# Two decoder blocks on one core: four buffers for rounded weights, casts three units ahead, and three units begun at a feed-forward start

## The chip, the cores and the metric

One core of a Trainium2 chip runs the whole program. Its engines: TensorE (matrix products), VectorE, ScalarE, GpSimd (POOL) and SyncE (SP), which here only starts loads. The metric is device time in microseconds (us), lower is better: 3300.0 as the median of three runs before the change.

## The reference, cut to what matters

Two blocks run one after the other over 256 tokens of width 1024. The first has two layers of attention and an expert layer each; the change leaves their computation alone. The second has two layers, each a feed-forward stage, a hybrid attention stage and another feed-forward stage:

```python
def swiglu(h, w_gate, w_up, w_down):              # D_FF = 2816
    return (jax.nn.silu(h @ w_gate) * (h @ w_up)) @ w_down

def hybrid_mixer(h, w_in, b_in, w_out, sinks, group_gain, rel_bias):
    proj = h @ w_in + b_in
    qa, ka, va, qb, kb, vb = jnp.split(proj, IN_SPLITS, axis=-1)
...
    ya = swa_attention(qa, ka, va, sinks, rel_bias[:, :SWA_Q_HEADS])
    yb = moba_attention(qb, kb, vb, rel_bias[:, SWA_Q_HEADS:])
    y = jnp.concatenate([rmsnorm(ya, group_gain[:SWA_WIDTH]),
                         rmsnorm(yb, group_gain[SWA_WIDTH:])], axis=-1)
    return y @ w_out

for l in range(DEPTH):                            # DEPTH = 2
    mod = (c_act @ ada_w[l] + ada_b[l])[:, None, :]
...
    h = rmsnorm(x, norm_pre[l, 0]) * (1.0 + sc1) + sh1
    x = x + 0.5 * g1 * rmsnorm(swiglu(h, ...), norm_post[l, 0])
    h = rmsnorm(x, norm_pre[l, 1]) * (1.0 + sc2) + sh2
    x = x + g2 * rmsnorm(hybrid_mixer(h, ...), norm_post[l, 1])
    h = rmsnorm(x, norm_pre[l, 2]) * (1.0 + sc3) + sh3
    x = x + 0.5 * g3 * rmsnorm(swiglu(h, ...), norm_post[l, 2])
```

## The kernel before, in words

**Stages.** The program runs ten stages: `mix0, peer0, mix1, peer1` (the first block), then `ffn0, hyb0, ffn1, ffn2, hyb1, ffn3`. Activations lie transposed: 8 chunks (`KD`) of 128 channels by 256 tokens.

**Units and the ring.** All weights come in one stream of units of 128 x 1024 words (512 KB) through a ring of four slots (`SLOTS`). SP (L449) starts the load of unit u as soon as `unit_done` says that units up to u-4 are done. A feed-forward stage has 22 columns of two units (gate and up) and then 22 units of the down projection; a hybrid stage has 26 units.

**Split products.** TensorE multiplies a rounded high part and a rest, so a unit is 8 x 3 matmuls of 256 columns (`products_split`, L479 to L481: high by high, high by low, low by high). ScalarE rounds a unit into `unit_high` (`high`, L1112, "cast" in this text); VectorE subtracts and writes the rest over the unit in its own ring slot (`low`, L1546, `unit_low`). The activations are split in the same way: in a feed-forward stage ScalarE writes the high part (`shift`, L1142) and VectorE the eight rests (`x_rest`, L1561). `unit_high` has two buffers, chosen by the number of the split unit modulo 2, so ScalarE may cast unit n+2 only when unit n is done.

**A feed-forward start.** `products_first` (L491, L492, L496) begins units u and u+1 together, kt by kt as the high activations come in: 32 matmuls on the high activations, then 16 on their rests. In each column loop ScalarE then casts two units ahead, applies `Silu` to the gate bank (L1405), and rounds the product (L1409); VectorE makes the rests, one modulation reduction (L1688, in all feed-forward stages but the last) and the product of the two banks (L1974). The banks alternate by column, so column f+2 waits (`ffn_h`) for the product of column f.

**A hybrid stage.** For each of four pairs of heads TensorE computes window scores (L557), the units b (query), b+1 (key) and b+2 (the next query), the turned probabilities (L572) and the outputs (L587, L588), then causal scores, a plain unit of values (L507) and again turns and outputs. VectorE takes the scores (`lowest`, L1651), normalizes (L1670) behind ScalarE's exponentials (L1178), and adds biases to the projections (`project`, L1877). In the fourth pair there is no next query and TensorE begins the first output unit.

**Between stages.** ScalarE squares (L1127 for the new x, L1161 for y), TensorE sums the squares with a matrix of ones (`sum_two` L522, `sum_pairs` L535) with idle products between (`busy`, L516), ScalarE takes the root, VectorE its reciprocal (L1580, L1614), then the normalized chunks (L1583). The first units of the next feed-forward stage are cast there (`norm_out`, and the end of `peer`). The order of all work on an engine is the order written out in its block; semaphores join them.

## Time and profile before

| what | value |
|---|---|
| median of three runs | 3300.0 us (3294.15, 3300.0, 3301.05) |
| profiled execution, span from first to last instruction | 3299.9 us |
| profiled execution, time beside its span | the profile lists the span alone |
| TensorE matmul busy | 3147.6 us, 95% of the span |
| VectorE busy | 2306.2 us, 70% |
| ScalarE busy | 1619.6 us, 49% |
| mean granted clock of TensorE | 0.986 |
| loads | 632.12 MB, mean 192 GB/s |

The page of the profile gives busy times by engine. A bracket at the end of a row of the timeline, as [2.45 <-DVE unit_low L1546], is the idle time of that engine ahead of the instruction and what ended it. DVE is VectorE, ACT is ScalarE, PE is TensorE. A row with x16 merges 16 instructions. In the rows of windows, PEclk is the granted clock: 1.00 is the upper level (2.4 GHz), 0.50 the lower (1.2 GHz).

### The profile page before, as it was taken

The numbers are of one execution on the slowest core, as the hardware profiler recorded it, in microseconds if no ns is written. First come the engines' busy times: TensorE is split into PE (matmuls) and PEld (weight loads), VectorE is DVE, ScalarE is ACT, GpSimd is POOL, SyncE is SP. The second block draws the span as 40 slices with busy tenths as digits, with TensorE's granted clock in tenths as the row PEclk, the third lists the DMA queues.
The fourth block names the chain that finished last, engine by engine and source line by source line (L and its number), as shares of the span: only waits on it lengthen the run. The fifth ranks groups of instructions, "written<-read, shape, count | busy, mean of one in ns | idle before, by whom it ended". The sixth has DMA issues, their size and how long they took to land. (4 is left out here: it accounts for less than half of the span.)

```text
span 3299.9 us, 61667 instructions
## 1 busy us (share of the span) xinstructions
PE 3147.6 (95%) x21286; PEld 2850.3 (86%) x21286; DVE 2306.2 (70%) x4242; ACT 1619.6 (49%) x3026; POOL 603.5 (18%) x644
## 2 busy tenths in 40 slices
PE   6998899999999999899999999999988999998898
PEld 5778899988887866899998888889978999997898
DVE  6649778877777345887887777777667767765654
ACT  1224468864444254345886444454454444445443
POOL 0106435520000000451554000000010000000000
PEclk9999999999999989999999999999999999999999
DMA  7634643358876322344435778768543885853354
GB/s 283 236 128 153 233 162 138 135 199 264 262 262 225 125 90 84 136 165 172 140 133 178 246 263 265 258 224 273 192 151 124 271 281 192 278 177 116 118 184 147
DMA packets 176620, 632.12 MB, mean 192 GB/s; under 512 B 23624, under 2 KB 23632, under 8 KB 175728
## 3 DMA queue, kind: packets, MB, share of 16 engines
q1 hardware_dynamic: 134416, 491.48, 43.1%
q0 software_dynamic: 42064, 139.07, 12.9%
q8 instruction: 66, 1.08, 0.1%
q14 instruction: 58, 0.48, 0.1%
q10 hardware_dynamic: 16, 0.01, 0.0%
HBM read 627.21 MB, written 9.50 MB: 193 GB/s over the span
## 5 line engine op out<-in xcount | busy, mean ns | idle before, releaser
L1546 DVE TENSOR_TENSOR unit_low<-ring,unit_high 128x1024 fp32r<-128x1024 f32 x752 | 971.1, 1292 | 435.9 <-ACT unit_high L1112 424.8
L1112 ACT CAST unit_high<-ring 128x1024 fp32r<-128x1024 f32 x808 | 845.5, 1046 | 736.1 <-PE ps L481 522.6
L479 PE MATMUL ps<-expert_x_high,unit_high 128*128 128x256 f32 x1968 | 568.3, 289 | 33.0 <-POOL unit_low L2251 25.2
L480 PE MATMUL ps<-expert_x_low,unit_high 128*128 128x256 f32 x1968 | 552.3, 281 | 0.0
L481 PE MATMUL ps<-expert_x_high,unit_low 128*128 128x256 f32 x1968 | 551.0, 280 | 0.0
L479 PE MATMUL ps<-norm_parts,unit_high 128*128 128x256 f32 x1536 | 438.4, 285 | 21.8 <-DVE unit_low L1546 21.8
L481 PE MATMUL ps<-norm_parts,unit_low 128*128 128x256 f32 x1536 | 435.8, 284 | 0.0
L480 PE MATMUL ps<-norm_parts,unit_high 128*128 128x256 f32 x1536 | 434.4, 283 | 0.0
L479 PEld LDWEIGHTS ps<-expert_x_high,unit_high 128*128 128x128 f32 x1968 | 373.3, 190 | 44.6 <-POOL unit_low L2251 25.2
L480 PEld LDWEIGHTS ps<-expert_x_low,unit_high 128*128 128x128 f32 x1968 | 371.0, 188 | 0.0
L481 PEld LDWEIGHTS ps<-expert_x_high,unit_low 128*128 128x128 f32 x1968 | 370.8, 188 | 0.0
L631 PE MATMUL ps<-unit_high,expert_high 128*128 128x512 f32 x1024 | 320.5, 394 | 6.8 <-ACT expert_high L1483 6.8
L631 PE MATMUL ps<-unit_low,expert_high 128*128 128x512 f32 x1024 | 324.7, 398 | 0.5 <-DVE unit_low L1546 0.5
L631 PE MATMUL ps<-unit_high,expert_low 128*128 128x512 f32 x1024 | 322.4, 396 | 0.0
L479 PEld LDWEIGHTS ps<-norm_parts,unit_high 128*128 128x128 f32 x1536 | 292.2, 190 | 26.6 <-issue 24.7
L480 PEld LDWEIGHTS ps<-norm_parts,unit_high 128*128 128x128 f32 x1536 | 294.3, 192 | 0.0
L481 PEld LDWEIGHTS ps<-norm_parts,unit_low 128*128 128x128 f32 x1536 | 291.9, 190 | 0.0
L1483 ACT CAST expert_high<-arena 128x256 fp32r (+1 forms) x256 | 103.7, 406 | 368.4 <-PE ps L631 363.7
L631 PEld LDWEIGHTS ps<-unit_high,expert_high 128*128 128x128 f32 x1024 | 193.4, 189 | 52.7 <-issue 7.0
L631 PEld LDWEIGHTS ps<-unit_high,expert_low 128*128 128x128 f32 x1024 | 193.2, 189 | 48.0
L631 PEld LDWEIGHTS ps<-unit_low,expert_high 128*128 128x128 f32 x1024 | 193.0, 189 | 45.2 <-DVE unit_low L1546 1.6
L467 PE MATMUL ps<-hT,ring 128*128 128x256 f32 (+1 forms) x944 | 218.9, 388 | 3.8 <-ACT hT L1142 3.3
(298 smaller groups left out, 5674.6 us busy)
## 6 DMA issues: line engine op xcount, KB each, us to landing
ring<-stream SPq DMA_DIRECT2D x914, 512.0 KB, 4.0
score<-ada POOLq DMA_DIRECT2D x128, 512.0 KB, 5.2
arena<-ada POOLq DMA_DIRECT2D x96, 512.0 KB, 5.2
arena<-bias_tiles POOLq DMA_DIRECT2D x48, 192.0 KB, 2.7
arena<-ada SPq DMA_DIRECT2D x8, 1024.0 KB, 17.0
bias_tiles<-bias_rows POOLq DMA_DIRECT2D x8, 768.0 KB, 18.1
x_home<-x POOLq DMA_DIRECT2D x2, 1024.0 KB, 6.1
x<-x_home POOLq DMA_DIRECT2D x2, 1024.0 KB, 7.8
```

Source lines behind the costliest of these rows:

```text
L467: mm = pe.matmul(out, w[:, kt, 0:m], rhs(kt), start=(kt == 0), stop=(kt == KD - 1))
L479: pe.matmul(out, hi[:, kt, :], xh[:, kt, :], start=(kt == 0), stop=False)
L480: pe.matmul(out, hi[:, kt, :], xl[:, kt, :], start=False, stop=False)
L481: mm = pe.matmul(out, lo[:, kt, :], xh[:, kt, :], start=False, stop=(kt == KD - 1))
L631: mm = pe.matmul(ps[4 + 2 * tt + b][:, :], act_part[:, a % 2, toks], w[:, b * 512:(b + 1) * 512], start=first and c == 0, stop=last and c ...
L1112: nc.scalar.copy(hi, ring[:, unit % SLOTS, :]).then_inc(whi_ready, 1)
L1483: nc.scalar.copy(ahi[:, slot, :], arena[:, j, :]).then_inc(ahi_ready, 1)
L1546: V.tensor_tensor(out=lo, in0=ring[:, unit % SLOTS, :], in1=hi, op=ALU.subtract).then_inc(wlo_ready, 1)
```

## The change: what it does

- `parts_of` gets four buffers for the high parts from `ffn0` on: the two of `unit_high` and two of a new tile, `unit_high_late`, over memory that the expert stages use. `expert_low` moves to another address.
- ScalarE casts three units ahead, not two, in the feed-forward loops and in the hybrid stages, and waits for an earlier unit accordingly. VectorE's rests follow; in a hybrid pair the rest of b+2 goes ahead of the normalization.
- Before a feed-forward stage a third unit is cast and its rest made.
- `products_first` begins three units: 32 matmuls of two units on the high activations, 16 of the third on them, then 24 on the activation rests. `unit_done` counts the first two units after the first 32; a new semaphore, `first_done`, tells ScalarE and VectorE when their banks are complete.

```diff
 ahi = over("expert_high", "pick", [P, 2, S])
-alo = over("expert_low", "r_out", [P, 2, S])
+alo = over("expert_low", "pick", [P, 2, S], 2 * S)
+late = over("unit_high_late", "pick", [P, 2, UNIT], 4 * S)
 ysb = flat[:, NE * S - TT * D:].rearrange("p (t n) -> p t n", t=TT)
...
 setup_done = sem("setup_done")
+first_done = sem("first_done")
 c_in = sem("c_in")
...
-    return whi[:, n % 2, :], wlo[:, unit % SLOTS, :]
+    if n < split0["ffn0"]:
+        return whi[:, n % 2, :], wlo[:, unit % SLOTS, :]
+    return (whi if n % 4 < 2 else late)[:, n % 2, :], wlo[:, unit % SLOTS, :]
...
-        parts = [[w.rearrange("p (k n) -> p k n", k=KD) for w in parts_of(unit + e, n + e)] for e in range(2)]
+        parts = [[w.rearrange("p (k n) -> p k n", k=KD) for w in parts_of(unit + e, n + e)] for e in range(3)]
         pe.wait_ge(wlo_ready, n + 2)
...
             pe.wait_ge(h_ready, h_from + kt + 1)
-            for out, (hi, lo) in zip(banks, parts):
+            for out, (hi, lo) in zip(banks[:2], parts):
                 pe.matmul(out, hi[:, kt, :], xparts[:, 0, kt, :], start=(kt == 0), stop=False)
-                pe.matmul(out, lo[:, kt, :], xparts[:, 0, kt, :], start=False, stop=False)
-        for kt in range(KD):
-            pe.wait_ge(xlo_ready, x_from + kt + 1)
-            for out, (hi, lo) in zip(banks, parts):
-                mm = pe.matmul(out, hi[:, kt, :], xparts[:, 1, kt, :], start=False, stop=(kt == KD - 1))
+                mm = pe.matmul(out, lo[:, kt, :], xparts[:, 0, kt, :], start=False, stop=False)
                 if kt == KD - 1:
                     mm.then_inc(unit_done, 1)
+        pe.wait_ge(wlo_ready, n + 3)
+        out, (hi, lo) = banks[2], parts[2]
+        for kt in range(KD):
+            pe.matmul(out, hi[:, kt, :], xparts[:, 0, kt, :], start=(kt == 0), stop=False)
+            pe.matmul(out, lo[:, kt, :], xparts[:, 0, kt, :], start=False, stop=False)
+        for e, (out, (hi, lo)) in enumerate(zip(banks, parts)):
+            for kt in range(KD):
+                if e == 0:
+                    pe.wait_ge(xlo_ready, x_from + kt + 1)
+                mm = pe.matmul(out, hi[:, kt, :], xparts[:, 1, kt, :], start=False, stop=(kt == KD - 1))
+            mm.then_inc(first_done if e < 2 else unit_done, 1)
...
-        def column(e, it=0, first=False):
+        def column(e, it):
             pe.wait_ge(ffn_h, it * 2 + (NF * no + e + 1))
-            if first:
-                products_first([ps[w][:, 0:S] for w in range(2)], u, n, xlo0[ph], KD * norm_no_h[ph])
-            else:
-                for w in range(2):
-                    products_split(ps[2 * e + w][:, 0:S], u + 2 * e + w, n + 2 * e + w,
-                                   xparts[:, 0], xparts[:, 1], it, 4)
-
-        column(0, 0, True)
-        column(1)
+            for w in range(2):
+                products_split(ps[2 * e + w][:, 0:S], u + 2 * e + w, n + 2 * e + w,
+                               xparts[:, 0], xparts[:, 1], it, 4)
+
+        pe.wait_ge(ffn_h, NF * no + 2)
+        products_first([ps[w][:, 0:S] for w in range(3)], u, n, xlo0[ph], KD * norm_no_h[ph])
+        products_split(ps[3][:, 0:S], u + 3, n + 3, xparts[:, 0], xparts[:, 1])
         with pe.Fori(1, NF // 2) as i:
...
             if nxt and q == (0 if ph.startswith("ffn") else 3):
-                wait_used(act, unit_last - 1)
+                wait_used(act, unit_last - 3)
                 high(start[nxt], split0[nxt])
...
         if nxt:
+            wait_used(act, unit_last - 1)
             high(start[nxt] + 1, split0[nxt] + 1)
+            high(start[nxt] + 2, split0[nxt] + 2)
...
         u, n = u + 4, n + 1
-        high(u, n)
-        wait_used(act, u - 1)
-        high(u + 1, n + 1)
+        for e in range(3):
+            high(u + e, n + e)
         g0 = COL["gain"][0] + KD * l
...
             exps(g, 1, window[1])
-            wait_used(act, b)
-            high(b + 2, m + 2)
+            nxt = b + 4 if i < 3 else b + 3
+            high(nxt, m + 3)
             turned(g, 0, window[0])
             turned(g, 1, window[1])
-            wait_used(act, b + 1)
-            if i < 3:
-                high(b + 4, m + 3)
-            else:
-                high(b + 3, m + 3)
+            wait_used(act, b)
+            high(nxt + 1, m + 4)
             g = g + 2
...
             turned(g, 1, full[1])
+            wait_used(act, b + 1)
+            high(nxt + 2, m + 5)
             if i < 3:
-                high(b + 5, m + 4)
                 gained(2 * i)
...
         u, n = u + 14, n + 11
-        for j in range(2, KD):
+        for j in range(4, KD):
+            wait_used(act, u + j - 4)
+            high(u + j, n + j)
             if j == 4:
...
                                      scale=1.0 / 512).then_inc(og_std, 1)
-            wait_used(act, u + j - 2)
-            high(u + j, n + j)
...
                 wait_used(act, g, i, 4)
-                high(g + 2, k + 2, i, 4)
+                high(g + 3, k + 3, i, 4)
+                if e == 0:
+                    act.wait_ge(first_done, 2 * no + 2)
                 nc.scalar.activation(sl[:, e, :], ps[2 * e][:, 0:S], ACT.Silu).then_inc(silu_ready, 1)
                 wait_used(act, g + 1, i, 4)
-                high(g + 3, k + 3, i, 4)
+                high(g + 4, k + 4, i, 4)
                 act.wait_ge(ffn_h, i * 2 + (NF * no + e + 3))
...
         u, n = u + 2 * NF, n + 2 * NF
-        with act.Fori(0, 5) as i:
+        with act.Fori(0, 4) as i:
             for e in range(4):
                 wait_used(act, u + e, i, 4)
-                high(u + e + 2, n + e + 2, i, 4)
+                high(u + e + 3, n + e + 3, i, 4)
+        for f in range(16, NF - 3):
+            wait_used(act, u + f)
+            high(u + f + 3, n + f + 3)
...
             high(start[nxt] + 1, split0[nxt] + 1)
+            high(start[nxt] + 2, split0[nxt] + 2)
...
             low(start[ph] + 1, split0[ph] + 1)
+            low(start[ph] + 2, split0[ph] + 2)
         if ph != "mix0":
...
                 lowest(g, k, window[k])
+            low(b + 2, m + 2)
             for k in range(2):
...
             project(qs[:, 1], ps[1], b4[:, i, :], -SCALE)
-            low(b + 2, m + 2)
             if i:
...
                 normalize(g, k, causal[k])
-            if i < 3:
-                low(b + 5, m + 4)
+            low(b + 5 if i < 3 else b + 4, m + 4)
             take_outputs(r + 1, i + 4)
...
         u, n = u + 14, n + 11
-        low(u + 2, n + 2)
         low(u + 3, n + 3)
...
             g, k = u + 2 * f, n + 2 * f
-            low(g + 2, k + 2)
+            low(g + 3, k + 3)
             if no < 3 and f >= 2:
...
             wait_used(dve, g + 1)
+            if f == 0:
+                dve.wait_ge(first_done, 2 * no + 2)
             V.tensor_tensor(out=hid[:, e, :], in0=ps[2 * e + 1][:, 0:S], in1=sl[:, e, :],
                             op=ALU.mult).then_inc(ffn_h, 1)
-            low(g + 3, k + 3)
+            low(g + 4, k + 4)
             dve.wait_ge(hhi_ready, NF * no + f + 1)
...
         for f in range(NF - 2):
-            low(u + f + 2, n + f + 2)
+            if f < NF - 3:
+                low(u + f + 3, n + f + 3)
             if no < 3 and f % 5 in (1, 3, 4):
...
                 m += 1

```

## Rows read from the trace of the kernel before

**Rows 1.** Windows by stage (ffn0, hyb0, hyb1): length, busy time of each engine.
```profile
core 0: us, PE busy (x) PEld busy (x) DVE busy (x) ACT busy (x) POOL busy (x), PEclk, DMA share, GB/s
2165.80:2359.10 193.30, 190.66 (x1584) 190.32 (x1585) 136.64 (x193) 88.94 (x121) 14.79 (x28) 0.99 0.76 258
2375.20:2501.20 126.00, 115.46 (x868) 102.87 (x868) 76.67 (x211) 60.82 (x154) 8.48 (x16) 0.99 0.41 141
...
2942.80:3070.80 128.00, 117.09 (x868) 104.50 (x868) 76.50 (x211) 60.81 (x154) 6.38 (x12) 0.97 0.36 122
```

**Rows 2.** Waits of TensorE from 2150 us on: total us, times, longest.
```profile
PE ps L479 <- DVE unit_low L1546: 21.8, 11, 2.5
...
PE ps L557 <- DVE arena L1877: 1.5, 2, 0.7
```

**Rows 3.** Windows: low clock stretches, first and last of four, and one after.
```profile
2175.70:2179.10 3.40, 3.40 (x19) 3.40 (x18) 0.26 (x1) 0.39 (x1) 0.00 (x0) 0.51 0.03 7
2179.10:2182.50 3.40, 3.40 (x30) 3.40 (x30) 1.65 (x2) 1.64 (x3) 0.00 (x0) 1.00 0.42 154
...
2991.40:2994.80 3.40, 3.40 (x18) 3.40 (x17) 0.48 (x1) 0.00 (x0) 0.00 (x0) 0.51 0.01 2
```

**Rows 4.** Timeline of TensorE at the start of ffn0: start us, us.
```profile
2169.78 2.07 PE L496 MATMUL ps<-norm_parts,unit_high 128*128 128x256 f32 x16
2174.30 0.36 PE L479 MATMUL ps<-norm_parts,unit_high 128*128 128x256 f32 x1 [2.45 <-DVE unit_low L1546]
```

**Rows 5.** Timeline of ScalarE and VectorE at the start of ffn0.
```profile
2171.85 1.04 ACT L1112 CAST unit_high<-ring 128x1024 fp32r<-128x1024 f32 x1 [2.37 <-PE ps L496]
...
2167.87 3.25 DVE L1561 SCALAR_TENSOR_TENSOR norm_parts<-hT,mods,norm_parts 128x256 fp32r<-128x256 f32 x8
2172.93 1.23 DVE L1546 TENSOR_TENSOR unit_low<-ring,unit_high 128x1024 fp32r<-128x1024 f32 x1 [1.81 <-ACT unit_high L1112]
```

**Rows 6.** Groups by line inside the column loop of ffn0: busy us, mean ns.
```profile
L480 PE MATMUL ps<-norm_parts,unit_high 128*128 128x256 f32 x313 | 88.0, 281 | 0.0
```

**Rows 7.** Timeline of TensorE and VectorE, second head pair of hyb0.
```profile
2412.96 0.38 PE L588 MATMUL ps<-arena 128*64 128x128 f32 x2
...
2421.98 0.35 PE L479 MATMUL ps<-norm_parts,unit_high 128*128 128x256 f32 x1 [1.88 <-DVE unit_low L1546]
...
2413.40 1.23 DVE L1546 TENSOR_TENSOR unit_low<-ring,unit_high 128x1024 fp32r<-128x1024 f32 x1 [3.23 <-ACT unit_high L1112]
...
2415.84 0.35 DVE L1651 CUSTOM_DVE_ANT_0 arena<-ps,arena 128x128 f32<-128x128 f32 x1 [0.26 <-issue]
...
2420.23 0.48 DVE L1877 TENSOR_SCALAR arena<-ps,prm 128x256 f32<-128x256 f32 x1
2420.62 1.22 DVE L1546 TENSOR_TENSOR unit_low<-ring,unit_high 128x1024 fp32r<-128x1024 f32 x1
```

**Rows 8.** Loads in ffn0 and at 2462 us; a late one in ffn1.
```profile
ring<-stream SPq DMA_DIRECT2D x58, 512.0 KB, 4.5
...
ring<-stream SPq DMA_DIRECT2D x2, 512.0 KB, 7.0
...
ACT unit_high L1112 <- DMA ring<-stream: 8.0, 3, 3.2
...
2623.14 1.05 ACT L1112 CAST unit_high<-ring 128x1024 fp32r<-128x1024 f32 x1 [3.25 <-DMA ring<-stream]
2624.09 0.38 ACT L1405 ACTIVATE arena<-ps 128x256 f32<-128x256 f32 x1
...
2625.50 0.39 PE L479 MATMUL ps<-norm_parts,unit_high 128*128 128x256 f32 x1 [1.41 <-DVE unit_low L1546]
```

**Rows 9.** Timeline of ScalarE and VectorE between peer1 and ffn0.
```profile
2155.40 1.06 ACT L1112 CAST unit_high<-ring 128x1024 fp32r<-128x1024 f32 x1
...
2159.44 2.35 DVE L1546 TENSOR_TENSOR unit_low<-ring,unit_high 128x1024 fp32r<-128x1024 f32 x2
2162.86 1.75 DVE L1580 RECIPROCAL stat<-stat 128x256 f32<-128x256 f32 x1 [1.06 <-ACT stat L1129]
```

**Rows 10.** Timeline of VectorE ahead of ffn2.
```profile
2730.85 1.75 DVE L1580 RECIPROCAL stat<-stat 128x256 f32<-128x256 f32 x1 [0.99 <-ACT stat L1129]
```

## The prediction

> **What bounds the kernel now.** The page's table of engines names TensorE as the busiest, so a gain can only come from its gaps or its clock. The windows by stage show where the gaps lie: a feed-forward stage is nearly solid (2.6 us idle of 193.3), a hybrid stage is idle for 10.5 us of 126.0 and 10.9 of 128.0 [rows 1]. The list of waits, asked for the second half of the span alone, names them: on 11 occasions `products_split` (L479) stood until VectorE had made a unit's rest, 21.8 us in all and 2.5 us at most [rows 2]. One of the 11 is a late load; ten are what the change touches: one at each of four feed-forward starts, three in each of two hybrid stages. After several of them TensorE was granted only the lower of its two clock levels for 3.4 us [rows 3]; the reader is to see 19 matmuls there and 30 in an equal stretch behind it.
>
> The sum is made against the profiled span, 3299.9 us; the page lists no other time of that execution, and the median of the three runs, 3300.0 (3294.15 to 3301.05), lies 0.1 us beside it.
>
> **The feed-forward start.** Units u and u+1 take 32 matmuls on the high part of x, then, from 2169.78, 16 on its rests; then TensorE is idle for 2.45 us [rows 4]. What it waits for: the cast of u+2 needs buffer 0, so the end of unit u, and starts at 2171.85; the rest of u+2 follows at 2172.93 and takes 1.23 us; TensorE goes on at 2174.30 [rows 4, 5]. Matmuls overlap: one lasts 0.28 us [rows 6], but 16 take 2.07, so they start 0.12 apart (2.07 less 0.28, over 15). A stall costs its idle time plus 0.16: 2.61 us here.
>
> After: u+2 is rounded beforehand. From 2169.78 TensorE does 16 matmuls of u+2 and 24 on rests, 40 x 0.12 = 4.8 us, up to 2174.5 on the old axis. `unit_done` for u comes after the first 32, near 2169.9. The cast of u+3 then ends near 2171.0, and its rest follows the eight activation rests, which end at 2171.12 [rows 5]: ready by 2172.4, 2.1 us before it is needed. The loads of u+4 and u+5 are also asked for 2 us earlier. The stall goes: 4 x 2.61 = 10.4 us.
>
> **The hybrid heads.** For each pair of heads TensorE projects units b, b+1, b+2; the third waits for its rest, 1.88 us in the row shown. VectorE makes that rest last: lowest scores, normalization (which waits for ScalarE's exponentials), the projection at 2420.23, then the rest at 2420.62 [rows 7]. After, the cast of b+2 is made one pair earlier, and its rest stands ahead of the normalization, in time that VectorE spent waiting for exponentials.
>
> What is late next is the projection `project(qs[:, 1])` (L1877), which TensorE awaits before b+2 overwrites its bank; at 2420.23 + 0.48 it alone would still leave 0.75 us. But the rest at 2413.40, which had waited 3.23 us for its cast, held up the copies of the outputs and, behind them, the lowest scores at 2415.84; after the change its cast comes before the causal scores, and the copies can start when TensorE's output matmuls end, 2412.96 + 0.38 = 2413.34, and not at 2413.40 + 1.14 [rows 7]. All of this moves 1.2 us forward, the moved rest fills 1.2 us of the wait for exponentials, and the projection ends near 2419.4, 0.5 us before TensorE is ready. Idle over the six: 21.8 less 4 x 2.45 less 1.4 for the late load [rows 8] is 10.6; plus 6 x 0.16: 11.5 us.
>
> The fourth pair has no third projection; there the scores wait for another projection, 1.5 us in the two stages [rows 2], which moves forward too: 0.9 us each with the overlap. But ScalarE must now cast an output unit ahead of the causal exponentials, and in the first hybrid stage that unit's load took 7.0 us [rows 8], asked for while POOL fetches modulation weights; the second has no such fetch (12 POOL operations for 16 [rows 1]). I take 0.2 + 0.9 = 1.1 us; bounds 0 and 1.8.
>
> **The clock.** The stretch at the lower level has 11 matmuls less than the one behind it [rows 3]: 11 x 0.12 = 1.3 us; half speed for 3.4 us would be 1.7; I take 1.4. Four such stretches follow the stalls in question (from 2175.7, 2445.3, 2742.3, 2991.4; first and last shown). Not each stall brought one, and they may come back elsewhere, above all behind stalls that stay. Bounds: 0 and 4 x 1.7 = 6.8; I take three net, 4.2 us.
>
> **What it costs.** Between the expert stage and the first feed-forward stage ScalarE gets one cast more, behind the old one at 2155.40 (1.06 us) and ahead of the squares that TensorE's sum awaits [rows 9]. Nothing covers it: 1.04 us. VectorE's third rest there is covered: the two old ones end at 2161.8 and the reciprocal then waited 1.06 us more for the root [rows 9], which now comes later. At the three other starts the extra rest lies in a wait of 0.99 us [rows 10] and lasts 1.14 to 1.23: 0.2 us in all. ScalarE's extra cast there falls into its wait for the new x. `alo` moves to another address: nothing.
>
> Inside the loops all stays, with no idle time now [rows 6]: the ring still has four slots, so a load starts when unit g-4 is done and its rest must be there three units (3 x 24 x 0.12 = 8.6 us) later. Loads take 4.5 us in the busier stages [rows 8], cast and rest 2.4: 1.7 us to spare, before as after. Four buffers buy nothing there. This slack hides the casts; past a landing of 6.2 us each further 0.1 us costs 0.1 per unit.
>
> Sum: 10.4 + 11.5 + 1.1 + 4.2 - 1.04 - 0.2 = 26.0 us, so 3274 us.
>
> **The rivals.**
> *The clock gives nothing back.* The stalls go, but as many low stretches stay. For it: of the four feed-forward stalls, alike, two led to one and two did not. Against: four of the ten did. 3299.9 - 21.8 = 3278 us. The Trainium skill (TensorE: Matmul & The Clock Gate, Part 1) says that the monitor of TensorE's activity runs freely and does not start afresh with the kernel; by that rule the place of a drop is a matter of chance. That alike stalls had unlike ends agrees.
>
> *The hybrid stall changes its owner.* The projection stays where it is and TensorE waits for it: 0.75 us in four pairs, 0.2 in two, 3.4 us given back, and two clock stretches (2.8) with them at most: 3277 to 3280 us. For it: a margin of 0.5 us worked out over six steps. Against: the 3.23 us ahead of the pair [rows 7].
>
> *The fourth unit stalls the start.* Its rest stands behind eight activation rests. Past 2.1 us of delay each 0.1 us is lost four times; a whole old stall would give 3284 us. Against: its cast needs only unit u's first 32 matmuls.
>
> *The change does nothing.* If loads were what ends the stalls, earlier casts would find no data: 3299 us. Only 3 casts in this half waited for a load, 8.0 us in all [rows 8].
>
> *Slower: ScalarE stands behind loads.* A cast three units ahead finds its load under way (asked for 2.9 us before, landing after 4.5), so ScalarE stands about 1.6 us at each unit, and the `Silu` and the copy behind it too. It happened once: a cast waited 3.25 us for its load, and the `Silu` behind it ran only at 2624.09, TensorE losing 1.41 [rows 8]. A column's product must be done before TensorE returns to its two banks, 8.6 us after the column's first unit; worked out, it is done after 5.5. The point is a landing of 6.2 us for the rest, 7.1 for the product. At 6.5 us over the 198 units of the three stages with modulation loads: 198 x 0.3 = 59 us, 3274 + 59 = 3333 us. Against: the 4.5. The Trainium skill (Perfetto Trace Analysis, section Per-engine timelines) says that ScalarE and VectorE take their instructions strictly in order; by that rule a late cast delays all behind it. The `Silu` at 2624.09 agrees.
>
> **How the numbers follow.** 3274 us has 0.60, the clock rival 0.16, the changed owner 0.09, the fourth unit 0.06, no change 0.04, slower 0.05. About 0.2%, 6.6 us, is what a measurement of this kernel can tell from no change. Faster takes the first four: 0.91; same 0.04; slower 0.05. The range: all clock stretches gone (2.6 more) and the whole fourth pair (0.7) give 3271, and one run before lay 5.9 under the median: 3264. Above, the rivals reach 3284, with a little scatter 3286. Left out are the last two cases and tails of the others.
>
> **What would show it.** Right: L479 waits for `unit_low` once or twice (the late load at 2623 may stay: it is a load's), not 11 times; 72 matmuls without a gap at each feed-forward start; 1.0 us more from the end of the expert stage to the next one's sum; casts that wait for loads many times with no TensorE gap behind them. Wrong: L479 waiting for the projection (L1877) in the hybrid stages; waits for `unit_low` inside the loops; as many stretches at the lower clock as now. A median above 3286 would mean that the order of ScalarE's or VectorE's queue costs what I hold to be hidden.

## The result and the profile after

The changed kernel takes 3286.9 us (median of five runs, 3284.5 to 3294.9), the kernel before 3300.0 (five runs beside them, 3294.2 to 3303.0): ratio 0.9961, 95% interval 0.9949 to 0.9972. It is faster by 13 us where 26 were forecast, and its median lies 0.9 us above the forecast's upper end. The profiled execution is the longest of the five: 3294.9 us, span 3292.9.

TensorE's waits from 2150 us on (total us, times, longest), beside [rows 2]:

```profile
PE ps L483 <- DVE unit_low L1560: 10.2, 10, 1.7
PE ps L621 <- DVE unit_low L1560: 9.7, 8, 1.8
PE ps L546 <- DVE arena L1582: 7.5, 2, 4.0
...
PE ps L583 <- DVE arena L1685: 4.3, 4, 2.9
```

L483 is the old L479, L621 the down projection's first matmul, L546 the sum of squares behind a hybrid stage (`sum_pairs`), L583 the turned probabilities. TensorE still waits for a unit's rest, 18 times in two lines, but no longer where it did. Windows by stage show where (length, busy time of PE, PEld, DVE, ACT, POOL, then granted clock, share and rate of the loads), for ffn0, hyb0, ffn1, ffn2, hyb1, ffn3:

```profile
2166.90:2360.60 193.70, 189.59 (x1584) 188.81 (x1585) 134.00 (x192) 85.56 (x120) 14.78 (x28) 1.00 0.75 255
2376.70:2498.40 121.70, 114.69 (x868) 103.02 (x868) 76.43 (x213) 61.07 (x155) 8.48 (x16) 0.97 0.43 145
2520.00:2720.80 200.80, 192.04 (x1585) 190.69 (x1586) 134.82 (x193) 85.40 (x120) 16.88 (x32) 0.99 0.73 249
2736.90:2934.70 197.80, 190.74 (x1584) 189.19 (x1585) 134.16 (x192) 84.61 (x119) 14.78 (x28) 1.00 0.73 247
2950.80:3068.50 117.70, 112.80 (x868) 101.13 (x868) 76.58 (x214) 61.72 (x156) 6.38 (x12) 1.00 0.40 131
3089.20:3277.90 188.70, 188.70 (x1585) 188.70 (x1586) 99.12 (x124) 84.86 (x119) 0.00 (x0) 1.00 0.52 173
```

The same windows of the kernel before for ffn1, ffn2 and ffn3 (ffn0 and the hybrid stages are in [rows 1]):

```profile
2524.00:2717.80 193.80, 189.59 (x1585) 188.87 (x1585) 137.27 (x194) 88.72 (x121) 16.90 (x32) 1.00 0.76 259
2733.90:2926.70 192.80, 190.35 (x1584) 190.18 (x1585) 136.52 (x193) 87.87 (x120) 14.78 (x28) 0.99 0.75 253
3093.70:3285.00 191.30, 188.86 (x1585) 188.68 (x1586) 101.13 (x125) 85.88 (x120) 0.00 (x0) 1.00 0.49 170
```

The hybrid stages are shorter by 4.3 and 10.3 us, and ffn3, which has no modulation loads, by 2.6. The other three feed-forward stages are longer, by 0.4, 7.0 and 5.0 us, although their stalls at the start are gone. The loss of time is in the feed-forward stages that fetch modulation weights, and in no other stage.

**The start.** TensorE, ScalarE and VectorE at the start of ffn0, beside [rows 4, 5] (start us, us):

```profile
2170.71 0.28 PE L502 MATMUL ps<-norm_parts,unit_high_late 128*128 128x256 f32 x1
...
2172.60 2.08 PE L508 MATMUL ps<-norm_parts,unit_high 128*128 128x256 f32 x16
2174.52 1.12 PE L508 MATMUL ps<-norm_parts,unit_high_late 128*128 128x256 f32 x8
...
2170.75 1.05 ACT L1121 CAST unit_high_late<-ring 128x1024 fp32r<-128x1024 f32 x1 [0.29 <-PE ps L496]
...
2172.02 1.22 DVE L1560 TENSOR_TENSOR unit_low<-ring,unit_high_late 128x1024 fp32r<-128x1024 f32 x1
```

No idle time stands between them. The fourth unit's cast waits for unit u's first matmuls; its rest is ready at 2173.24, 2.4 us before the 72 matmuls end at 2175.64.

**The loops.** The chain that ended last (the work that led, step by step, to the last instruction) holds 17 ring loads inside the loops of ffn0 to ffn2, four of them in ffn0; in `start_kept`, below, it holds one. The chain of the kernel before reaches back only to 3036.3 us and says nothing of these stages. POOL's modulation loads no longer leave every 5.7 us. First the chain (start us, us), then POOL's loads after, then those of before; L1703 is the modulation reduction, the old L1688:

```profile
2198.68 6.90 DMA ring<-stream
2228.40 6.90 DMA ring<-stream
...
2288.32 6.83 DMA ring<-stream
```

```profile
2185.68 0.53 POOL L2376 DMA_DIRECT2D arena<-ada  x1 [23.48 <-DVE small L1703]
2191.51 0.53 POOL L2376 DMA_DIRECT2D arena<-ada  x1 [5.31 <-DVE small L1703]
2198.00 0.53 POOL L2376 DMA_DIRECT2D arena<-ada  x1 [5.97 <-DVE small L1703]
2204.07 0.53 POOL L2376 DMA_DIRECT2D arena<-ada  x1 [5.54 <-DVE small L1703]
2210.82 0.53 POOL L2376 DMA_DIRECT2D arena<-ada  x1 [6.21 <-DVE small L1703]
2215.09 0.53 POOL L2376 DMA_DIRECT2D arena<-ada  x1 [3.74 <-DVE small L1703]
```

```profile
2194.12 0.53 POOL L2360 DMA_DIRECT2D arena<-ada  x1 [5.11 <-DVE small L1688]
2199.91 0.53 POOL L2360 DMA_DIRECT2D arena<-ada  x1 [5.26 <-DVE small L1688]
```

Before, a modulation load left 0.8 us behind every other ring load, column after column. After, the distances are 5.8, 6.5, 6.1, 6.8, 4.3 us: the load slides back against the ring loads and jumps forward in every fifth column. The late ring loads of ffn0 are 29.7 to 30.1 us apart (a fourth left at 2258.19), ten units, which is the same five columns. What such a load does, on ScalarE, VectorE and TensorE:

```profile
2205.60 1.05 ACT L1121 CAST unit_high_late<-ring 128x1024 fp32r<-128x1024 f32 x1 [3.94 <-DMA ring<-stream]
...
2206.68 1.23 DVE L1560 TENSOR_TENSOR unit_low<-ring,unit_high_late 128x1024 fp32r<-128x1024 f32 x1 [2.56 <-ACT unit_high_late L1121]
...
2207.96 0.39 PE L483 MATMUL ps<-norm_parts,unit_high_late 128*128 128x256 f32 x1 [0.89 <-DVE unit_low L1560]
```

Counted from issue to landing, behind the first four of each stage, 18 ring loads of ffn0 to ffn2 take over 6.2 us; before it was 2. Each of the 18 waits stands behind a late load of its own: 16 behind one of these, the two shortest (0.15 and 0.17 us) behind loads of 6.16 and 6.08. Two loads over 6.2 us have no wait.

Why the loads slide can be read from ScalarE's waits from 2150 us on:

```profile
ACT unit_high L1121 <- DMA ring<-stream: 223.9, 117, 5.0
ACT unit_high_late L1121 <- DMA ring<-stream: 216.3, 104, 5.2
```

Three casts of that half waited for a load before [rows 8], 221 after. A cast used to start when TensorE had done a unit; now it starts when a load lands. The rest follows the cast, VectorE's modulation reduction stands behind the rest, and its end lets POOL start the next modulation load. So the time at which a ring load lands sets when a modulation load leaves. That this load in turn delays ring loads is a reading so far; the experiments test it.

**The first hybrid stage's fourth pair** got worse: ScalarE, then TensorE.

```profile
2464.85 1.04 ACT L1121 CAST unit_high<-ring 128x1024 fp32r<-128x1024 f32 x1 [4.17 <-DMA ring<-stream]
...
2467.66 0.55 PE L583 MATMUL ps<-prm,arena 128*128 128x128 f32 x3 [2.88 <-DVE arena L1685]
```

### The profile page after: what moved, and what is told of

It reads as the page before. It is cut to its first block, busy times and chain, and to the rows that moved or that the text cites. A ratio compares the mean times of both kernels' runs of the same rounds, so it can differ in the third digit from the quotient of the medians.

```text
span 3292.9 us, 61632 instructions
## 1 busy us (share of the span) xinstructions
PE 3143.2 (95%) x21286; PEld 2844.8 (86%) x21286; DVE 2299.4 (70%) x4242; ACT 1612.4 (49%) x3026; POOL 601.9 (18%) x644
## 4 chain that ended last, share of the span: by engine, by line
PE 82%; DMA 5%; DVE 4%; ACT 3%; POOL 2%; DVEq 1%; issue 1%; ACTq 0%; SPq 0%
PE ps L642 21%; PE ps L483 11%; PE ps L485 10%; PE ps L484 10%; PE ps L471 7%; DMA ring<-stream 5%; PE ps L621 2%; PE ps L623 2%; PE ps L518 2%; PE ps L622 2%; POOL unit_low L2267 2%; PE ps L1035 2%; PE ps L1034 2%; ACT unit_high L1121 1%; DVE unit_low L1560 1%
## 5 line engine op out<-in xcount | busy, mean ns | idle before, releaser
L1560 DVE TENSOR_TENSOR unit_low<-ring,unit_high 128x1024 fp32r<-128x1024 f32 x600 | 784.3, 1308 | 273.2 <-ACT unit_high L1121 265.1
L1121 ACT CAST unit_high<-ring 128x1024 fp32r<-128x1024 f32 x656 | 686.3, 1046 | 533.9 <-PE ps L485 270.7
L483 PE MATMUL ps<-expert_x_high,unit_high 128*128 128x256 f32 x1968 | 567.4, 288 | 33.5 <-POOL unit_low L2267 24.0
L485 PE MATMUL ps<-norm_parts,unit_low 128*128 128x256 f32 x1504 | 424.2, 282 | 0.0
L483 PEld LDWEIGHTS ps<-expert_x_high,unit_high 128*128 128x128 f32 x1968 | 372.2, 189 | 44.8 <-POOL unit_low L2267 24.0
L1560 DVE TENSOR_TENSOR unit_low<-ring,unit_high_late 128x1024 fp32r<-128x1024 f32 x152 | 185.9, 1223 | 149.5 <-ACT unit_high_late L1121 148.6
L485 PEld LDWEIGHTS ps<-norm_parts,unit_low 128*128 128x128 f32 x1504 | 283.3, 188 | 0.0
L1121 ACT CAST unit_high_late<-ring 128x1024 fp32r<-128x1024 f32 x152 | 159.3, 1048 | 223.0 <-DMA ring<-stream 216.3
L483 PE MATMUL ps<-norm_parts,unit_high_late 128*128 128x256 f32 x752 | 213.7, 284 | 6.6 <-DVE unit_low L1560 6.6
L483 PE MATMUL ps<-norm_parts,unit_high 128*128 128x256 f32 x752 | 213.5, 284 | 3.6 <-DVE unit_low L1560 3.6
```

The lines of the kernel that those rows point to most:

```text
L483: pe.matmul(out, hi[:, kt, :], xh[:, kt, :], start=(kt == 0), stop=False)
L485: mm = pe.matmul(out, lo[:, kt, :], xh[:, kt, :], start=False, stop=(kt == KD - 1))
L1121: nc.scalar.copy(hi, ring[:, unit % SLOTS, :]).then_inc(whi_ready, 1)
L1560: V.tensor_tensor(out=lo, in0=ring[:, unit % SLOTS, :], in1=hi, op=ALU.subtract).then_inc(wlo_ready, 1)
```

## The experiments

Each kernel ran in turn with the kernel before; times are medians, ratios are to the kernel before with 95% intervals. The first three ask whether the loops' stalls come from the modulation loads' places; `loop_two_hyb_before` measures the hybrid part.

### loop_two_ahead

```diff
-                        high(g + 3, k + 3, i, 4)        # ScalarE, column loop, behind unit g
...
                         nc.scalar.activation(sl[:, e, :], ..., ACT.Silu)
                         wait_used(act, g + 1, i, 4)
-                        high(g + 4, k + 4, i, 4)
+                        high(g + 3, k + 3, i, 4)
                         ...                             # copy of the product
+                        wait_used(act, g + 2, i, 4)
+                        high(g + 4, k + 4, i, 4)
```

VectorE's rests and reductions move with the casts. Expected: 

> The changed kernel, but inside the feed-forward loops a cast again waits for the unit two before it, as before the change; the start with three units, the four buffers and the hybrid part stay. Theory (casts that wait for ring loads hand the landing times on to VectorE's reductions and so to POOL's modulation loads, which slide until one leaves just ahead of a ring load): in the three stages with modulation loads these leave again at even distances, 0.7 to 0.9 us behind every other ring load; the 18 waits for a unit's rest (19.9 us) fall to 0 to 2; 3286.9 - 19.9 - 18 x 0.16 = 3264 us, 3261 to 3269. Rival (ring loads land late there because the stage starts earlier and the ring is out of step, wherever the casts stand): 14 or more of the 18 waits stay and the time is 3283 to 3290 us.

Measured: 3283.1 us (3281.3 to 3286.2), ratio 0.9952 (0.9938 to 0.9965). The modulation loads leave every 5.6 to 5.8 us again, 0.7 to 0.9 us behind a ring load but for a few places, and seven waits for a rest are left:

```profile
PE ps L483 <- DVE unit_low L1561: 7.9, 5, 1.8
...
PE ps L621 <- DVE unit_low L1561: 0.6, 2, 0.4
```

The theory missed its time, 3261 to 3269 us. The time lies in the rival's range, but not by the rival's cause, as its 14 or more waits aren't there. Four of the five at L483 are one at each feed-forward start, a gap of 2.05 us from start to start: this edit had put the fourth unit's cast behind the first `Silu`, which waits for the 72 matmuls' first 64. The loops' stalls are gone, and the edit made four of its own; `start_kept` below mends that.

### ada_on_turns

```diff
...                                                     # turns: the second unit of the next column
+                    if q >= m + SLOTS:                  # POOL, ahead of a modulation load
+                        pool.wait_ge(unit_done, start[ph] + turns[q - m - SLOTS])
+                        G.memset(gtmp[:, 0:3, :], 0.0)
+                        pool.drain()
                     pool.dma_start(ada_ffn[:, q % SLOTS], ada[q]).then_inc(ada_late[q % SLOTS], 16)
```

Expected: 

> The changed kernel with all its casts three ahead, but each modulation load inside a feed-forward stage also waits until TensorE has done the second unit of the next column, and then for a small fill on POOL (about 0.7 us), so that it leaves at a fixed place between ring loads. Theory: casts still wait for loads, but no modulation load slides; at most 4 of the 18 waits for a rest stay; 3264 to 3270 us. Rival (ScalarE and VectorE standing in order behind loads make the stalls by themselves): 14 or more waits stay, 3283 to 3290 us.

Measured: 3272.8 us (3269.3 to 3278.1), ratio 0.9917 (0.9903 to 0.9931): 14 us less than the changed kernel, 2.8 above the theory's span. POOL and the waits:

```profile
2257.20 0.53 POOL L2381 DMA_DIRECT2D arena<-ada  x1 [0.63 <-issue]
2261.24 0.74 POOL L2379 MEMSET arena<- 128x768 f32 x1 [3.52 <-PE ps L485]
2262.62 0.53 POOL L2381 DMA_DIRECT2D arena<-ada  x1 [0.63 <-issue]
```

```profile
PE ps L621 <- DVE unit_low L1560: 1.1, 1, 1.1
PE ps L483 <- DVE unit_low L1560: 0.6, 1, 0.6
```

Of the 18 waits two are left, and all casts are still three ahead and still wait for loads (216.2 and 208.5 us in all). So the standing of ScalarE and VectorE behind loads is not what makes these stalls; the places of the modulation loads do.

### no_ada_loads

```diff
-                for q in range(m, m + 32):
+                for q in range(m, m + 32 if no == 0 else m):    # POOL
                     if q >= ADA_FFN + SLOTS:
-                        pool.wait_ge(ada_used, q - SLOTS + 1)
+                        continue
```

VectorE's reductions wait only for the first four. Expected: 

> The changed kernel without the modulation loads of the three feed-forward stages but the first four; the reductions stay and work on what lies in the buffers, so the modulation vectors of the later stages are not the reference's. Theory: no ring load of these stages lands after 6 us, their landings go from 4.4 to about 3.3 us, and none of the 18 waits for a rest is left; 3260 to 3266 us. Rival (the order of VectorE's queue, the reduction ahead of the product and the rest, makes the stalls): the reductions are still there, so the waits stay, 3283 to 3290 us.

Measured: 3269.2 us (3265.1 to 3275.0), ratio 0.9912 (0.9895 to 0.9928), 3 us above the span. No wait for a rest is left from 2150 us on, the median landing in these stages is 3.2 us, the longest 5.1. VectorE's order is cleared: the reductions were all there. What is left out here is the loads alone, so the vectors of the later stages are not the reference's. The median also lies 4 us under `start_kept`'s and `ada_on_turns`', but the intervals overlap: that the modulation loads still cost this much in place, the fourth pair of the first hybrid stage among it, is not shown.

### loop_two_hyb_before

The hybrid stages of the kernel before in `loop_two_ahead`. Expected: 

> The first kernel of this series with the hybrid heads put back as they were (casts and rests two ahead): of the change only the feed-forward starts and the buffers are left. By the sum of the prediction the hybrid part is worth 11.5 + 1.1 us and one to two stretches of the clock (1.4 each): 14.0 to 15.4 us more than the first kernel, about 3279 us if that one takes 3264. Rival (the lost microsecond of the fourth pair and one changed owner take much of it back): 6 to 10 us more. In the trace the six waits for a rest at the third projection, 2.45 us each, are back, and the four starts stay without a gap.

Measured: 3297.4 us (3292.7 to 3303.5), ratio 0.9994 (0.9985 to 1.0003): 14.3 us above `loop_two_ahead`, inside the prediction's size (14.0 to 15.4). The six waits are back, at 1.4 to 2.2 us and not 2.45. The expectation's last clause failed, as the starts have the stall of `loop_two_ahead`.

### start_kept

As `loop_two_ahead`, with the fourth unit ahead of the first `Silu`:

```diff
+                    if first:                           # ScalarE, first column only
+                        high(g + 3, k + 3)
+                        act.wait_ge(first_done, 2 * no + 2)
                     nc.scalar.activation(sl[:, e, :], ..., ACT.Silu)
```

Expected: 

> As loop_two_ahead, but at each feed-forward start the cast and the rest of the fourth unit stand ahead of the first Silu and product again, as in the changed kernel (loop_two_ahead had put them behind and stood 2.05 us at each of the four starts). Theory: the four gaps go, 4 x (2.05 + 0.16) = 8.8 us, and none comes back in the loops: 3283.1 - 8.8 = 3274 us, down to 3269 if stretches at the lower clock go with them. Rival (what is left of the loss is not the loops' and not the starts' but the clock or the place of the casts): 3280 us or more with the gaps gone.

Measured: 3273.6 us (3269.6 to 3279.7), ratio 0.9922 (0.9909 to 0.9936). The sum 3283.1 - 8.8 = 3274 holds. The first three feed-forward stages, in windows:

```profile
2166.90:2355.70 188.80, 188.80 (x1585) 188.80 (x1586) 135.50 (x192) 87.92 (x120) 14.79 (x28) 1.00 0.77 261
2515.30:2705.50 190.20, 188.95 (x1585) 188.72 (x1586) 136.28 (x193) 87.80 (x120) 16.89 (x32) 1.00 0.78 263
2721.60:2910.40 188.80, 188.78 (x1584) 188.79 (x1585) 135.53 (x192) 86.37 (x119) 14.77 (x28) 1.00 0.76 259
```

They are solid but for one late load in ffn1 (1.2 us); ffn3 takes 188.8 us too. This is the change with its starts and heads, but with loops two ahead, in which the loads keep their places as the prediction supposed.

### start_kept_edges

On top of `start_kept`:

```diff
+                if no:                                  # POOL, first loads of ffn1 and ffn2
+                    pool.wait_ge(unit_done, start[ph])
```

Expected: 

> As start_kept, and the first four modulation loads of the second and the third feed-forward stage wait until the stage before has done its last unit, so that they fall between two stages and not under the output units of the first hybrid stage (where units 684 and 685 landed after 7 to 8 us) or under the end of a feed-forward stage. Theory: the gap at the fourth pair of the first hybrid stage goes from 3.2 to 3.5 us back to 1.2, as in the second; 2 to 4 us less than start_kept. Rival (that gap is the order of ScalarE's queue, an output unit cast ahead of the causal exponentials): it stays above 3 us and the time is that of start_kept within 1 us.

Measured: 3268.5 us (3265.9 to 3271.1), ratio 0.9899 (0.9887 to 0.9912): 5.1 us under `start_kept` and 18 under the changed kernel, the shortest median of all; the theory had 2 to 4. ScalarE's cast of the output unit and TensorE at the first hybrid stage's fourth pair, as above:

```profile
2457.32 1.06 ACT L1121 CAST unit_high<-ring 128x1024 fp32r<-128x1024 f32 x1
...
2462.47 0.55 PE L583 MATMUL ps<-prm,arena 128*128 128x128 f32 x3 [0.93 <-DVE arena L1694]
```

The cast no longer waits for its load, which lands after 3.2 us and not after 8.0. The gap (from start to start) is 1.21 us where `start_kept` had 3.12; the load, not ScalarE's order, made it. In the profiled execution of `start_kept` the granted clock then stood at its lower level for 10.2 us, from 2461.9; here it does not fall in this stage.

### start_kept_hyb_before

The hybrid stages of before in `start_kept`. Expected: 

> As start_kept with the hybrid heads put back: of the change the feed-forward starts alone. By the prediction's sum the starts are worth 10.4 - 1.24 us and one or two stretches of the clock (1.4 each), so 10.6 to 12 us less than before: 3288 to 3290 us beside 3300, and 14 to 15 us above start_kept. Rival (a start that is earlier gives the time back in the loops): 3294 us or more.

Measured: 3289.1 us (3286.5 to 3295.9), ratio 0.9964 (0.9952 to 0.9976). The starts alone give 3300.5 - 3289.1 = 11.4 us, the hybrid part 3289.1 - 3273.6 = 15.5 us.

### before_ada_late

```diff
+                    if q >= m + SLOTS:                  # POOL, in the kernel before
+                        for r in range(2):
+                            G.memset(gtmp[:, 0:3, :], 0.0)
+                            pool.drain()
```

Expected: 

> The kernel before, with nothing of the change, but each modulation load of the feed-forward stages behind the first four of a stage leaves about 1.6 us later (two small fills on POOL ahead of it), so 0.4 to 0.7 us ahead of a ring load where it was 2.1. Theory (what counts is a modulation load that leaves just ahead of a ring load; in the changed kernel ring loads so placed landed after 5.7 us in the mean and 7.7 at most): mean landing of those loads 5.3 to 6.0 us, 15 to 40 new waits for a unit's rest inside the loops of the three stages, 3310 to 3335 us. Rival (loads are late only where casts wait for loads, three ahead): landings stay at 4.4 to 4.7 us, no new wait, 3298 to 3303 us.

Measured: 3345.8 us (3331.2 to 3358.3), ratio 1.0133 (1.0110 to 1.0156). It does not test the theory. VectorE's waits from 2150 us on, and POOL:

```profile
DVE arena L1688 <- DMA arena<-ada: 65.6, 30, 4.3
```

```profile
2197.04 0.53 POOL L2364 DMA_DIRECT2D arena<-ada  x1 [0.56 <-issue]
2197.56 0.76 POOL L2362 MEMSET arena<- 128x768 f32 x1
2201.37 0.75 POOL L2362 MEMSET arena<- 128x768 f32 x1 [3.04 <-issue]
```

The second fill stood until 2201.37; the load issued at 2197.04 had landed at 2201.22. The first drain waited for it, the loads went out one by one, and VectorE ran out of modulation weights.

### before_ada_close and before_ada_apart

The edit of `ada_on_turns` in the kernel before, with a fill of seven or of three chunks.

Expected of the first: 

> before_ada_late mended: there POOL's drain between the two fills stood until the modulation load before it had landed, the loads came one after the other and VectorE stood 65.6 us in 30 waits for modulation weights, so its 3345.8 us say nothing of the place of the loads. Here, in the kernel before, each modulation load behind the first four of a stage waits, as in ada_on_turns, until TensorE has done the second unit of the next column, and then for one fill of 1792 words (estimate 1.7 us by the 0.74 of 768) and a drain of 0.6, so that it leaves 0.3 to 0.6 us ahead of a ring load. Theory: these ring loads land after 5.3 to 6.5 us where they took 4.65, no wait of VectorE for modulation weights, 15 to 40 new waits for a unit's rest in the loops, 3310 to 3340 us. Rival (loads are late only where casts wait for loads): 4.4 to 4.8 us, no new wait, 3298 to 3303 us.

Expected of the control: 

> The control to before_ada_close: the same wait and drain, but a fill of 768 words, so that each modulation load leaves 1.3 to 1.6 us ahead of a ring load. Theory: the ring loads land as before (4.4 to 4.9 us in the mean), no new wait, 3298 to 3303 us. Rival (the wait or the fill on POOL, not the place of the load, costs the time): as slow as before_ada_close.

Measured: 3307.4 us (3297.7 to 3313.0), ratio 1.0014 (1.0005 to 1.0024), and 3307.1 us (3300.7 to 3314.7), ratio 1.0016 (1.0006 to 1.0025). The theory as put here fell: its 15 to 40 new waits and its late landings are not there. The rival was right on both and missed the time by 4 us. In `before_ada_close` the modulation load at 2261.67 leaves 0.67 us ahead of the ring load at 2262.34, and so it goes on every 5.7 us; the landings of this ring load and of the next, and POOL:

```profile
ring<-stream SPq DMA_DIRECT2D x1, 512.0 KB, 4.4
...
ring<-stream SPq DMA_DIRECT2D x1, 512.0 KB, 3.3
```

```profile
2261.67 0.53 POOL L2365 DMA_DIRECT2D arena<-ada  x1 [0.63 <-issue]
...
2267.37 0.53 POOL L2365 DMA_DIRECT2D arena<-ada  x1 [0.63 <-issue]
```

A near place alone makes no load late: the pair lands after 4.4 and 3.3 us. Both kernels are 5 us slower than the kernel before. It isn't the distance, as that differs between them; the control's rival, the wait or the fill on POOL, fits, but how they cost the time stays open.

Both kernels, put beside the changed one, showed the missing condition. Take the ring loads of the loops with a modulation load under 1 us ahead, and ask how long the ring load before was still to come. In the changed kernel, behind the first four loads of a stage, where it came 1 to 2 us later, 17 of 18 landed after 6.2 to 7.7 us and one after 5.4 (mean 7.0); where it came sooner, 14 took 4.4 to 5.2; where later still, 2 of 13 took over 6. In `before_ada_close` it came within 1 us 52 times of 55, and none of the 55 took over 5.0. The kernel before has one load with the condition, and it is the late one of [rows 8], 7.4 us. The load of 2198.68 is such a case:

```profile
ring<-stream SPq DMA_DIRECT2D x1, 512.0 KB, 4.4
...
arena<-ada POOLq DMA_DIRECT2D x1, 512.0 KB, 7.4
ring<-stream SPq DMA_DIRECT2D x1, 512.0 KB, 6.9
```

The first row is the ring load issued at 2195.81, 1.58 us from landing when the third leaves at 2198.68; the modulation load had left at 2198.00. Three loads are under way at once, and the last two land together near 2205.5. That the slide brings the three together is read from these traces; no kernel made it happen by itself. Casts three ahead aren't needed for it: in `before_ada_late` 9 of 14 such cases took over 6 us. Nor is the condition enough: in `ada_on_turns` and `three_ahead_edges` 6 of 8 stayed under 6.

### three_ahead_edges

`ada_on_turns` with the edges of `start_kept_edges`. Expected: 

> ada_on_turns with the first four modulation loads of the second and third feed-forward stage held to the stage's edge, as in start_kept_edges: all casts three ahead, all modulation loads in fixed places. If casts three ahead are worth nothing inside the loops: start_kept_edges' 3268.5 us within 2 us. If the earlier casts do give something once the loads are in place (a late load is met by a cast that is already there): 3264 us or less. If they still cost: 3272 us or more.

Measured: 3272.1 us (3263.7 to 3275.5), ratio 0.9901 (0.9887 to 0.9916), which is `start_kept_edges`' ratio within both intervals. The median lies where the expectation put a cost, but the kernel before was 1.8 us longer beside it. No gain of casts three ahead inside the loops is seen; whether they cost nothing or some 3 us is not decided.

## Why the prediction was wrong

**The step that failed** is "Inside the loops all stays", with its "1.7 us to spare, before as after". The 1.7 us were worked out from landings of 4.5 us, and landings were taken as given, so the loops stand in the sum at nothing. They were not given: by the landing, the cast, the rest and the reduction the change itself moved the modulation loads, and 18 ring loads went past the 6.2 us that the prediction had named as the point. With the modulation loads held or left out, and the casts still three ahead, two waits and none are left of the 18. [rows 6] shows only L480, ahead of which no unit's rest is awaited; the loops of the kernel before had indeed two waits for a rest in all, 1.41 and 0.34 us, both in ffn1. In the profiled executions ffn0 to ffn2 take 592.3 us with the change and 567.8 in `start_kept`, 24.5 more, of which the 18 waits with 0.16 of overlap each are 22.8; by medians it is 3286.9 - 3273.6 = 13.3 us.

**The rest of the sum held, in part by luck.** `start_kept`, which differs from the changed kernel in the loops alone, gives 3300.5 - 3273.6 = 26.9 us beside a sum of 26.0. The stalls and the costs came as worked out; the fourth pair and the clock were put too high, and a wait that nobody had counted made up for them.
- *Feed-forward starts*: 10.4 us by the prediction; ffn3 shows 2.6 for one. With the cost and the clock 11.4 measured, 10.6 to 12 worked out.
- *Hybrid heads*: all six stalls gone. In the pair that the prediction followed, the projection was to end near 2419.4 and ended at 2419.47, VectorE's L1892 at 2418.99 and 0.48 long. With the fourth pair and the clock 15.5 measured, 14.0 to 15.4 worked out.
- *Fourth pair*: 1.1 us was wrong in its parts. In the second hybrid stage a gap of 1.0 is gone; the first went from 1.00 + 1.21 to 3.15, by the load of 8.0 us that the prediction had feared (7.0 in [rows 8]). Together nothing, inside the bounds of 0 and 1.8.
- *Clock*: 4.2 us. All four named stretches are gone, but others came, behind longer waits: 6.8 us from 2469.1, behind the fourth pair, and 3.4 from 2653.4, behind a wait in the loops. From 2150 us on the granted clock stood at its lower level for 38.9 us of the span before and 25.1 after. Inside the six stages that is 17.1 us (the four and one more, at 3046.1) and 10.2: two stretches less where the prediction took three, 2.8 us at its 1.4. The other 6.8 us went between the stages, where no run shows what a stretch costs. The rival in which as many stretches stay does not hold for this execution.
- *Costs*: 1.04 us ahead of ffn0. TensorE's wait there went from 1.38 to 2.32, 0.94 more.
- Not foreseen: the wait of `sum_pairs` behind each hybrid stage shrank from 9.6 to 7.5 us together.

**The rivals.** "ScalarE stands behind loads" was right that rests come late in the loops past a landing of 6.2 us, and wrong in the way and the size. Its 198 late units were 18, late by a feedback that it did not have, and the kernel got faster, not slower. In `ada_on_turns` the casts stand behind loads nearly as long (425 us beside 440), and all but two of the waits are gone; so the cause that the prediction tied to a median above 3286, the order of ScalarE's or VectorE's queue, is not by itself the one that cost. The Trainium skill (DMA: Bandwidth & Descriptors, section Issuing engines are not separate DMA queues) says that loads of SP and of POOL run on the same DMA engines. By that rule a modulation load that moves must be weighed as a cost to the ring's loads; the two that landed together near 2205.5 agree. The prediction had held that the Trainium skill's rule of strict order (Perfetto Trace Analysis, Per-engine timelines) speaks of delays behind a late cast. It does so here as well: behind the cast that waited 3.94 us the copy of the product ran only at 2206.55. But the order also carried a time from one queue to another, which is the half that was not followed.

## What to carry to other kernels

When a wait on an engine's progress becomes a wait on a load, follow what stands behind it, over the queues, to the next load that it starts: a stream that was paced by the engine is then paced by landings, and can slide against the others. A slack worked out from a median landing holds only while the loads keep their places. Take the new buffers where they end a stall (here the starts and the heads), and leave the steady loop paced by the busiest engine: that version, with the first fetches of a stage held to its edge, took 3268.5 us.

## What the runs showed of the hardware

- A load that is late is late in a few of its 16 parts: of the 18 ring loads over 6.2 us, eleven have one part over 6 us, the others two to four. Of that of 2198.68, twelve parts had landed after 4.1 us, the last three after 6.2, 6.9 and 6.9; of that at 2228.40, twelve after 4.5 and four after 6.8 to 6.9. What held those few is not seen in the trace.
- In `before_ada_late` POOL's drain behind a load that it had issued stood until the load had landed (2201.22, the next fill at 2201.37; 2206.78 and 2206.92): 80 of its 84 second fills began 0.14 or 0.15 us after the landing. As a delay between loads it serves only where the load before has landed.
- In `before_ada_close`, with a modulation load under 1 us ahead of a ring load (0.65 in the mean), that ring load landed after 4.52 us in the mean and the next after 3.35; in the kernel before, with it 0.8 us behind a ring load, that one landed after 4.42 and the next after 4.63. The near place was the better one for landings, though not for the time.
